# A transformer block's expert choice, split into four blocks: one inside the query projection, three during the expert gather, with the norm applied after the products

### What is the reference?

```python
def peer_ffn(xn, w_q, sub_keys, u_tab, v_tab):          # xn = rmsnorm(x, ffn_norm_w)
    qp = (xt @ w_q).reshape(T, PEER_HEADS, 2, PEER_QUERY_DIM // 2)
    scores = jnp.einsum('thpd,hpkd->thpk', qp, sub_keys)
    s_top, i_top = lax.top_k(scores, PEER_TOPK)
    cand_s = s_top[:, :, 0, :, None] + s_top[:, :, 1, None, :]     # 16 x 16 pairs
    best_s, best_pos = lax.top_k(cand_s, PEER_TOPK)
    idx = ...                                            # expert numbers, 8 heads x 16
    g = jax.nn.softmax(best_s, axis=-1)
    h = jax.nn.gelu(einsum('td,thkd->thk', xc, u_tab[ic]))
    return einsum('thk,thkd->td', gc * h, v_tab[ic])
```

### What was edited?

The norm's factor is taken out of the query products. The products now run on the raw rows with the norm's weights in `Ah` and `Al`; `xn` becomes the raw rows by the weights. The factor `rstd` of a token scales its scores alike, which leaves the order of keys and pairs as it was; it comes in as `scale=` of the exponential and of the gelu. `scale_rows` and its 32 transposes in one stream go; tiles 0 and 1 are turned between the `w_out` pieces (at `w` 22 and 26), tiles 2 and 3 at pieces 1 and 2 of the first query job, the sub-keys at its piece 4. Key scores of job `j` are multiplied at piece 2 of job `j`+1.

The choice is cut into four blocks (tile, half of the heads). Block 0 stands on DVE between the conversions of jobs 2 and 3. Blocks 1 to 3 are cut into eight pieces each, and one piece stands in each of the steps 4 to 27 of the gather; for this the first 32 groups are written out on DVE and ACT. ACT moves the scores that blocks 1 to 3 need out of `big` (`scm_moved`), so that all first-round gathers can start at once. POOL waits for one block's numbers at a time.

```diff
@@ DVE, first query job
+            for hq in range(4, 8):
+                conv(J_WQ, hq)
+                if hq < 6:
+                    take_tile("norm3", 3, H_NORM3, hq - 2)
...
-            rms(3, 40)
-            scale_rows()
-            take_transposed(X["norm3"], 3, H_NORM3)
+            conv(J_WQ + 1, 0)
+            conv(J_WQ + 1, 1)
+            dve.wait_ge(sq_done, 40)
             dve.wait_ge(gbc_landed, 32)
             for m in range(MT):
-                V_.tensor_tensor(xn[:, m, :], tm[:, m, :], gbc[:, :], ALU.mult).then_inc(xn_ready, 1)
...
+                link(V_.tensor_tensor(xn[:, m, :], xr[:, m, :], gbc[:, :], ALU.mult))
+                conv(J_WQ + 1, 2 + m)
+            rms(3, 40)
+            second(J_WQ + 1)
+            wait_aux_evac(dve, X["psc"] + 0)
+            best_keys(0, 0, scm[0][0], early[0])
+            first(J_WQ + 2)
+            second(J_WQ + 2)
+            wait_aux_evac(dve, X["psc"] + 2)
+            best_keys(0, 4, scm[0][1], early[0])
+            conv(J_WQ + 3, 0)
+            conv(J_WQ + 3, 1)
+            pair_sums(0, 0, early[1])
...
+            conv(J_WQ + 3, 6)
+            pair_keys(0, ALU.logical_shift_right, 4, i1, early[3])
+            conv(J_WQ + 3, 7)
+            pair_keys(1, ALU.bitwise_and, 15, i2, early[3])
+            expert_numbers(0, 0)
+            expert_weights(0, 0)
+
+            def route(step):
+
+                block = step // 8
+                piece, m, hh = step % 8, block // 2, block % 2
...
+                if piece == 0:
+                    best_keys(m, 8 * hh, scores[0], work)
+                elif piece == 1:
+                    best_keys(m, 8 * hh + 4, scores[1], work)
+                elif piece == 2:
+                    pair_sums(m, hh, cand)
+                elif piece == 3:
+                    first_pairs(cand, candw)
+                elif piece == 4:
+                    second_pairs(candw)
+                elif piece == 5:
+                    pair_keys(0, ALU.logical_shift_right, 4, i1, oh)
+                elif piece == 6:
+                    pair_keys(1, ALU.bitwise_and, 15, i2, oh)
+                    expert_numbers(m, hh)
+                else:
+                    expert_weights(m, hh)
...
+                if m == 0:
+                    for i in range(per // 2):
+                        for g in range(GROUPS):
+                            dots(0, i, g)
+                            if g:
+                                weights(0, i, g - 1)
+                            step = GROUPS * i + g
+                            if step == 4:
+                                dve.wait_ge(scm_moved, 3)
...
+                            if 4 <= step < 28:
+                                route(step + 4)
+                        weights(0, i, GROUPS - 1)
@@ ACT, behind the last query job
+            nc.scalar.copy(eacc[:, 3072:4096], big[:, 5120:6144]).then_inc(scm_moved, 1)
             for m in range(MT):
...
+                nc.scalar.copy(scr[1 + m][0], scm2[m]).then_inc(scm_moved, 1)
+            take_scores(3, [scr[1 + m][1] for m in range(MT)])
...
+                nc.scalar.activation(bv, bv, ACT.Exp, scale=rstd[:, block // 2:block // 2 + 1]).then_inc(best_exp, 1)
...
+                            if step in (10, 18, 26):
+                                best_weights((step - 2) // 8)
@@ PE, query jobs
+            for j in range(4):
+                def before(hq):
+                    if j == 0:
+                        if hq in (1, 2):
+                            wait_acc_evac(pe, A_WOUT + 9 + hq)
+                            turn_tile("norm3", hq + 1)
+                        wait_aux_evac(pe, X["norm3"] + hq)
+                        if hq == 4:
...
+                                turn(X["skt"] + u, [(n * P, sk[:, 4 * u + n, :]) for n in range(4)])
+                    elif hq == 2:
...
+                        key_scores(j - 1)
+                cols_job(J_WQ + j, A_WQ + j, before=before)
+            key_scores(3)
@@ POOL
             pool.wait_ge(idx_ready, 1)
-            for n in range(4):
-                wait_aux_evac(pool, X["psc"] + 4 + n)
+            pool.wait_ge(scm_moved, 3)
+            wait_aux_evac(pool, X["psc"] + 6)
+            wait_aux_evac(pool, X["psc"] + 7)
             for g in range(GROUPS):
                 take_experts(0, 0, g)
-                if g < 2:
-                    rows_u(g)
-                rows_v(g)
-            pool.wait_ge(idx_ready, MT)
-            pool.wait_ge(routed, MT)
-            for g in range(2, GROUPS):
-                rows_u(g)
...
+                rows_u(g)
+                rows_v(g)
...
+            with pool.Fori(1, per // 2) as i:
+                more_rows(0, i)
+            pool.wait_ge(idx_ready, 2)
+            with pool.Fori(per // 2, per) as i:
+                more_rows(0, i)
+            pool.wait_ge(idx_ready, 3)
...
+            pool.wait_ge(idx_ready, 4)
...
```

More of the change, by code:

```diff
@@ L316, in build @@
         o_split = sem("o_split")
[L317 to L318 removed]
+        scm_moved = sem("scm_moved")
         best_shift = sem("best_shift")
@@ L726, in _, with take_scores @@
                         conv(J_WQ, w - 32)
+                    if w in (25, 29):
+                        take_tile("norm3", 3, n - 1)
                 wait_acc_evac(act, A_WOUT + 8 + n)
                 tile_squares(n, ss)
-            root(3)
-            take_transposed(X["norm3"], 3)
-            for j in range(4):
-                n = j % 2
-                second(J_WQ + j)
+            def take_scores(j, homes):
+                for m in range(MT):
+                    k = X["psc"] + 2 * j + m
+                    act.wait_ge(aux_done, k + 1)
+                    nc.scalar.copy(homes[m], aux(k)[:, :].rearrange("p (h k) -> p h k", h=4)).then_inc(aux_evac[k % 4], 1)
@@ L736, in _ @@
+            for j in range(4):
+                for hq in range(4, 8):
+                    conv(J_WQ + j, hq)
+                    if j == 0 and hq < 6:
+                        take_tile("norm3", 3, hq - 2)
+                    if j in (1, 2) and hq == 5:
+                        take_scores(j - 1, [scm[m][j - 1] for m in range(MT)])
+                    if j == 3 and hq == 5:
+                        take_scores(2, scm2)
                 if j < 3:
                     first(J_WQ + j + 1)
+                if j == 0:
+                    root(3)
@@ new lines, in _ @@
+            conv(J_WQ + 3, 2)
+            conv(J_WQ + 3, 3)
+            conv(J_WQ + 3, 4)
+            first_pairs(early[1], early[2])
+            conv(J_WQ + 3, 5)
+            second_pairs(early[2])
+            conv(J_WQ + 3, 6)
[7 more added lines that the diff above has]
+                piece, m, hh = step % 8, block // 2, block % 2
+                work, cand, candw, oh = late
+                scores = scr[0] if block == 2 else scr[1 + m]
+                if piece == 0:
[15 more added lines that the diff above has]
+                    expert_weights(m, hh)
@@ new lines, in _, with dots @@
+            per = SLOTS // (GROUPS * EG)
+            def dots(m, i, g):
+                dve.wait_ge(u_landed[g], 16 * EG * (m * per + 1) + i * (16 * EG))
+                for b in range(EG):
+                    V_.tensor_tensor_reduce(out=ubuf[g][b], in0=ubuf[g][b], in1=xn[:, m, :], scale=1.0,
+                                            scalar=0.0, op0=ALU.mult, op1=ALU.add,
+                                            accum_out=hcur[:, g * EG + b:g * EG + b + 1]).then_inc(dots_done[g], 1)
```

310 lines of the change are left out of this document (151 added, 159 removed).

### What does the profiler show before the change?

One profiled execution on the slowest core, in us unless ns is written; L12 is line 12 of the kernel. 1 busy time (PEld: TensorE's weight loads), 2 busy tenths in 40 slices (PEclk: granted clock), 3 DMA queues, 4 the chain that ended last, 5 costly groups with the idle time before them and its releaser, 6 DMA issues.

```text
span 3188.5 us, 32280 instructions
## 1 busy us (share of the span) xinstructions
PE 2756.8 (86%) x12706; PEld 1973.0 (62%) x12706; DVE 1669.8 (52%) x2461; ACT 831.3 (26%) x1210; POOL 704.0 (22%) x647
## 2 busy tenths in 40 slices
PE   8999999999999999879892487877877778777879
PEld 7999899988998887767791233333333333333347
DVE  4455555544555554435559755555554555555544
ACT  4444444433444443225440000000000000000033
POOL 0000000000000000000001355555555555555500
PEclk9999999999999999879996789898898998989889
DMA  7445555565555565322432699999999999999953
GB/s 245 159 159 170 178 182 185 185 198 187 184 185 187 195 207 184 90 93 80 145 132 101 273 422 422 422 422 422 422 422 393 422 422 422 422 422 422 422 213 118
DMA packets 229892, 839.64 MB, mean 263 GB/s; under 512 B 16135, under 2 KB 23651, under 8 KB 163732
## 3 DMA queue, kind: packets, MB, share of 16 engines
q0 software_dynamic: 73728, 536.90, 40.5%
q1 hardware_dynamic: 155004, 298.44, 28.5%
q10 hardware_dynamic: 1048, 2.70, 0.3%
HBM read 835.86 MB, written 2.13 MB: 263 GB/s over the span
## 4 chain that ended last, share of the span: by engine, by line
PE 64%; DMA 13%; DVE 9%; issue 6%; POOL 6%; ACT 1%; POOLq 0%; ACTq 0%; DVEq 0%
DMA big<-in_peer_u,idxc 13%; PE bank L1797 12%; PE bank L1388 8%; PE bank L1391 8%; PE bank L1390 8%; PE bank L1410 7%; PE bank L1414 7%; PE bank L1412 7%; DVE big L1317 3%; POOL idxc L1843 2%; POOL big L1852 2%; POOL vrows L1859 1%; PE bank L1742 1%; PE bank L1743 1%; PE bank L1744 1%
## 5 line engine op out<-in xcount | busy, mean ns | idle before, releaser
L1797 PE MATMUL bank<-vrows,eacc 128*128 128x512 f32 x2048 | 1006.3, 652 | 357.1 <-DVE eacc L1330 356.8
L819 DVE TENSOR_TENSOR wl<-raw,wh 128x1024 fp32r<-128x1024 f32 (+1 forms) x544 | 653.4, 1210 | 740.0 <-ACT wh L483 739.7
L1797 PEld LDWEIGHTS bank<-vrows,eacc 128*128 128x128 f32 x2048 | 420.7, 210 | 942.7 <-issue 675.0
L1317 DVE CUSTOM_DVE_ANT_0 big<-big,tmp 128x2048 f32<-128x2048 f32 x256 | 576.3, 2289 | 587.0 <-DMA big<-in_peer_u,idxc 586.6
L483 ACT CAST wh<-raw 128x1024 fp32r<-128x1024 f32 (+1 forms) x544 | 560.9, 1037 | 772.9 <-PE bank L1391 408.4
L1410 PE MATMUL bank<-Ah,wh 128*128 128x256 f32 x1792 | 508.9, 284 | 3.4 <-DVE Al L809 2.9
L1414 PE MATMUL bank<-Ah,wl 128*128 128x256 f32 x1792 | 507.8, 283 | 0.0
L1412 PE MATMUL bank<-Al,wh 128*128 128x256 f32 x1792 | 507.8, 283 | 0.0
L1410 PEld LDWEIGHTS bank<-Ah,wh 128*128 128x128 f32 x1792 | 344.7, 192 | 4.0 <-issue 3.9
L1412 PEld LDWEIGHTS bank<-Al,wh 128*128 128x128 f32 x1792 | 344.8, 192 | 0.1
L1414 PEld LDWEIGHTS bank<-Ah,wl 128*128 128x128 f32 x1792 | 344.7, 192 | 0.0
(11 more groups left out here) (245 smaller groups left out, 2265.5 us busy)
## 6 DMA issues: line engine op xcount, KB each, us to landing
raw<-in_mlp_w SPq DMA_DIRECT2D x128, 1024.0 KB, 5.1
raw<-in_sb_w_qkv SPq DMA_DIRECT2D x48, 1024.0 KB, 5.1
raw<-in_w_in SPq DMA_DIRECT2D x28, 1024.0 KB, 5.0
raw<-in_sb_w_o SPq DMA_DIRECT2D x16, 1024.0 KB, 5.1
raw<-in_w_out SPq DMA_DIRECT2D x16, 1024.0 KB, 5.0
raw<-in_peer_w_q SPq DMA_DIRECT2D x16, 1024.0 KB, 5.0
raw<-in_ple_w_gate SPq DMA_DIRECT2D x16, 1024.0 KB, 5.1
big<-in_peer_u,idxc POOLq DMA_INDIRECT x256, 13.1
```

What stands on the lines that cost most here:

```text
L819: V_.tensor_tensor(wlv[hq % 4][:, :, 0:width], raw_half[hq][:, :, 0:width], whf[hq % 4][:, :, 0:width], ALU.subtract).then_inc(split_done, 1)
L1317: V_.tensor_tensor_reduce(out=ubuf[g][b], in0=ubuf[g][b], in1=xn[:, m, :], scale=1.0, scalar=0.0, op0=ALU.mult, op1=ALU.add, accum_out=hcu ...
L1797: mm = nc.tensor.matmul(banks[4 * m + n][:, :], diag[g][b], vbuf[g][b][:, n * 512:n * 512 + 512], start=False, stop=last and g == GROUPS - ...
```

### How long did it take before?

| | |
|---|---|
| median of 3 runs | 3187.57 us (3186.78 to 3188.75) |
| the profiled execution | 3190.64 us, its span 3188.5 us |
| mean granted TensorE clock | 0.929 of full speed |
| PE, DVE, ACT, POOL busy | 86%, 52%, 26%, 22% of the span |
| gather queue | 73,728 packets, 536.90 MB |

### What was predicted before the run?

The gather was taken as limited by DMA bytes, behind a serial choice on DVE. Earlier query jobs, POOL start and first dots bring the last dots from 3038.53 to 2953.6, 85 us off the 3187.57 median: 3103 us, range 3093 to 3130.

### What happened to the run time?

The edit saved 2.5% of the run time.

The changed kernel takes **3107.48 us** in the median of four runs (3106.39 to 3109.64), the kernel before 3187.18 beside it: a ratio of 0.9749, with a 95% interval of 0.9737 to 0.9761. That is 79.7 us less. The forecast was 3103, with a range of 3093 to 3130.

A forecast was written before the change was run, and what follows sets the result against it.

The forecast's parts named there:

- Start of the query jobs: First query product on PE: at 1569.7 us instead of 1586.2, the norm gone from PE's path, moved transposes costing 1.91.
- Length of the jobs: Four query jobs on PE: job 0 ends at 1596.6, three more of 24.9 us end at 1671.4, against 1684.32.
- Rival B: Query jobs: DVE sets the pace, conversions wait for pieces of block 0, costing up to 10 us: 3113; chance 0.10.
- Start of POOL: After the query jobs: ACT's copies take about 4.8 us behind PE's end, POOL starts at 1676.2 instead of 1731.25.
- First dots: Start of the gather on DVE: 9.2 us after POOL's start (3.5 plus 5.7), at 1685.4.
- Gather: First to last dots: 127 periods of 9.986 us, 1268.2 in all, last dots at 2953.6 instead of 3038.53.
- three blocks beside the gather I price at nothing: Gather steps with pieces: 3.6 us a step fits DVE's idle 4.8 a group, the queue's 6 us covers the rest.
- long straight code beside a full queue: Gather with written-out steps: named as something the trace does not show, given no price of its own.
- Tail: Everything behind the start of group 127's dots: taken as untouched.
- Rival A: Gather's 24 written-out steps: POOL held by DVE or DVE late, giving back 15 to 43 us: 3118 to 3146; chance 0.14.
- rival D: First gather round: DMA idles afterwards until weights, sums and refills run in, so no gain, 3187; chance 0.02.
- Rival C: Gather: PE becomes the bound at a low clock, 4.7 us over the period, 150 us for 32 groups: 3253; chance 0.03.

The follow-up runs named there:

- Run 3: Changed kernel with the query products waiting again for the norm's factor and the scaled rows: 3120.68 us, ratio 0.978.
- Run 1: Changed kernel with block 0 of the choice placed behind the last conversion of the query jobs instead of between the conversions: 3124.89 us, ratio 0.980.
- run 4: Changed kernel with every piece of blocks 1 to 3 executed twice in its gather step: 3161.97 us, ratio 0.9912.
- run 5: Changed kernel with the copy of tile 0's sums, and ACT's squares, moved behind tile 1's first round at the change of tile: 3103.42 us, ratio 0.9741.
- run 6: Changed kernel with the first group's u and v fetched as soon as block 0's numbers stand, not behind ACT's score copies: 3103.83 us, ratio 0.9738.
- run 7: Changed kernel with the second half of tile 0 (32 groups without pieces) written out on PE, DVE, ACT and POOL: 3107.24 us, ratio 0.975.
- run 9: Changed kernel with tile 1's last 32 groups written out on DVE alone, each with 24 unread one-column copies: 3115.95 us, ratio 0.9772.
- run 11: Changed kernel with the edits of run 5 and run 6 together: 3102.35 us, ratio 0.973.
- run 10: Changed kernel with DVE's groups 4 to 27 as a loop of three turns of eight groups instead of written out: 3105.61 us, ratio 0.9736.
- run 12: Changed kernel with the edits of run 5, run 6 and run 10 together: 3095.25 us, ratio 0.9707.
- run 8: Changed kernel with the pieces of blocks 2 and 3 at every second group (12 to 42), 16 more groups written out on DVE and ACT: 3108.62 us, ratio 0.9754.

### Why was the prediction right?

The sum went by the start of group 127's dots, 85 us earlier; it is 82.2. That it came so near is in part luck: 1.8 us of the earlier start, below, belong to the execution and hide as much of the gather's loss. Term by term:

- **Start of the query jobs.** Forecast 1569.7, found 1567.82; but SP's load of the sub-keys, ahead of the whole stage, already stands 1.8 us earlier in this execution than in the one of before (1536.54 against 1538.33), so the moved transposes cost 1.8 (priced 1.9). Run 3 shows what the norm's place is worth.
- **Length of the jobs.** PE is busy 98.00 of 98 us and waits 0.6 us for `wl` in all. The products end at about 1668.95; the forecast was 1671.4, or 1669.6 with the 1.8 taken off. Rival B (DVE late) did not come. Run 1 shows that the cover holds and what it is worth.
- **Start of POOL.** 4.2 us behind PE's products (priced 4.8). **First dots:** 10.2 behind POOL's first copy (priced 9.2); the two first transfers landed a microsecond later than the row that I took.
- **Gather.** 1272.92 us against 1268.2: the one mis-sized term, 4.7 us. The step that failed is "three blocks beside the gather I price at nothing". The covers that I named did hold: DVE's idle time (run 4), POOL's issues (1.24 us for `u` with pieces, 1.07 without, 1.12 over all, and the DMA at full share), the next period at the two worst steps (10.22, then 9.65). What I had only mentioned, "long straight code beside a full queue", and given no price, took 4 of the 4.7 in this execution, the longest of the eight that have this stretch as it is; runs 1, 3, 5, 6, 7, 9 and 11 need 282.17 to 283.27 us for its 28 groups, 2.5 to 3.7 over the kernel before. Shown by run 9, which makes these periods without any choice, and by runs 10 and 12, which keep the choice and lose all but one of the periods.
- **Tail.** 1.3 us shorter, forecast unchanged.

The profiled executions differ by 83.8 us (3190.64 to 3106.82), the medians by 79.7. So the steps miss by 1.2 us in the pair of profiles, and 4.1 of the 5.3 between 85 and 79.7 come from which executions were profiled: that of before was 3.5 above its median, that of the changed kernel 0.7 below. The stages ahead of the change vary. The first query product, at 1567.82 here, stands between 1569.74 and 1572.97 in the eight profiles of runs 5 to 12, whose code ahead of it is the same.

The Trainium skill's rule on the shared port ("SBUF — State Buffer", § "SBUF: two separate sides"), which the prediction weighed, would by its estimate have given 3124. The rows show a part of it: an issue of `u` took 0.17 us more with pieces beside it, and POOL's idle time took that; a copy of the numbers took less (0.92 us against 1.30). Rival A's sign (DMA share under 0.97) did not show, nor rival D's: from 1684 to 2004 us the DMA share is 1.01. Rival C's sign shows in part, once: PE pauses 6.79 us ahead of its sums at 1941.69, with a granted clock of 0.50 between 1938 and 1947, and the transfers dip to 368 GB/s from 1956 to 1964. Pauses as long stand without such a dip in run 8 (6.85 us at 1823.32) and in the kernel before (7.05 at 1825.39), so the pause alone does not explain the dip; run 8, without the dip, was no faster.

### What carries over to other kernels?

Work that an engine does between two waits for a transfer-bound stream costs nothing as long as it fits, and how far it fits can be read from the idle time of one period; doubling the pieces shows the edge. Where a loop is written out to place such pieces, ask how much straight code the engine then fetches over the same DMA engines: a loop over equal blocks took back all but one of the long periods here. What starts a transfer-bound stretch, and every pause in it, moves its end one for one, so look at the first issue and at the seams before looking at the steady part.

### What did the hardware show that I had not expected?

- A packet of 8 KB on queue q14, whose record takes some 0.33 us, sets one of the sixteen completions of every later transfer of the saturated gather back by 0.9 to 1.0 us, until the gather next pauses, with the total rate unchanged. Where that one is the last, the landing is late by as much: at 4 of 4 packets in groups 12 to 32 of the changed kernel and at 7 of 8 in run 9. Where it has room, nothing shows: the first packet of run 9, and the packet of the changed kernel's period 5. A packet of 16 KB on q8 moves one by 1.5 to 1.7 us; it cost some 0.8 us in period 3 of runs 7, 8, 9, 11 and 12, and nothing at the four places of run 7. The updates carry no engine's name, so that the sixteen are the sixteen DMA engines is inferred from their number; why the delay is three times the record's 0.33 us stays open.
- The Trainium skill, "Runtime: NRT & Kernel Launch", § "Instruction fetch mechanics", says that an engine streams its code in blocks over a DMA queue of its own and that crossing a block is mostly hidden. For the fetching engine the trace agrees: DVE still waits 4.38 us for rows in a period of 10.93. The transfers beside it pay.
